# Three chunks instead of two in the tail of each output projection, and the first turn moved ahead of the last tile

**Profiler page.** How to read it: one execution, slowest core, us unless ns; L and a number is a source line. 1 busy time by engine, 2 the same in 40 slices (tenths; PEclk the granted TensorE clock), 3 DMA queues, 4 the chain that set the end, 5 groups by cost and what they waited for, 6 DMA issues and landing times.

```text
span 2433.9 us, 26205 instructions
## 1 busy us (share of the span) xinstructions
PE 2354.9 (97%) x11108; PEld 1938.3 (80%) x11108; DVE 835.0 (34%) x910; ACT 447.4 (18%) x712; POOL 1283.4 (53%) x734
## 2 busy tenths in 40 slices
PE   7999999999989999999999999999899999999999
PEld 6888888788768888888888888778657788888887
DVE  2323103576534333203333203420568733323013
ACT  2111003222313111003111102111257111111011
POOL 4666665654015666665666665666100456666654
PEclk9999999999679999999999999999889999999999
DMA  4333332221002333322333332233000222333332
GB/s 158 101 96 95 96 97 76 87 76 55 9 27 87 95 97 102 96 95 75 99 95 95 98 101 75 91 95 97 27 1 1 65 91 87 95 98 101 105 94 71
DMA packets 55580, 201.06 MB, mean 83 GB/s; under 512 B 6408, under 2 KB 6536, under 8 KB 55336
## 3 DMA queue, kind: packets, MB, share of 16 engines
q1 hardware_dynamic: 53712, 193.62, 25.6%
q10 hardware_dynamic: 1752, 5.77, 0.6%
HBM read 197.27 MB, written 2.10 MB: 82 GB/s over the span
## 4 chain that ended last, share of the span: by engine, by line
PE 69%; DVE 4%; ACT 2%; issue 0%; DMA 0%; DVEq 0%; ACTq 0%
PE psum L340 13%; PE psum L342 13%; PE psum L341 13%; PE psum L400 6%; PE psum L402 6%; PE psum L401 6%; PE psum L478 2%; PE psum L821 1%; ACT junk L1035 1%; PE psum L813 1%; PE psum L438 1%; PE psum L850 1%; PE psum L592 1%; PE psum L959 1%; PE psum L960 1%; PE psum L961 1%
## 5 line engine op out<-in xcount | busy, mean ns | idle before, releaser
L322 POOL TENSOR_SCALAR w_hi<-w_raw 128x1024 fp32r<-128x1024 f32 (+1 forms) x365 | 394.6, 1081 | 1103.7 <-PE psum L342 602.5
L324 POOL TENSOR_TENSOR w_lo<-w_raw,w_hi 128x1024 fp32r<-128x1024 f32 (+1 forms) x365 | 889.2, 2436 | 30.4
L340 PE MATMUL psum<-u_hi,w_hi 128*128 128x512 f32 (+1 forms) x2072 | 790.8, 382 | 13.3 <-DVE u_lo L1432 4.7
L341 PE MATMUL psum<-u_hi,w_lo 128*128 128x512 f32 (+1 forms) x2072 | 786.7, 380 | 0.0
L342 PE MATMUL psum<-u_lo,w_hi 128*128 128x512 f32 (+1 forms) x2072 | 786.6, 380 | 0.0
L340 PEld LDWEIGHTS psum<-u_hi,w_hi 128*128 128x128 f32 x2072 | 390.3, 188 | 90.4 <-issue 7.0
L342 PEld LDWEIGHTS psum<-u_lo,w_hi 128*128 128x128 f32 x2072 | 390.2, 188 | 73.7
L341 PEld LDWEIGHTS psum<-u_hi,w_lo 128*128 128x128 f32 x2072 | 390.4, 188 | 73.1 <-issue 0.5
L400 PE MATMUL psum<-w_hi,hidden_hi 128*128 128x512 f32 x768 | 298.8, 389 | 0.0
L401 PE MATMUL psum<-w_lo,hidden_hi 128*128 128x512 f32 x768 | 298.8, 389 | 0.0
L402 PE MATMUL psum<-w_hi,hidden_lo 128*128 128x512 f32 x768 | 298.8, 389 | 0.0
(11 more groups left out here) (261 smaller groups left out, 1781.3 us busy)
## 6 DMA issues: line engine op xcount, KB each, us to landing
w_raw<-in_ffn_in SPq DMA_DIRECT2D x176, 512.0 KB, 3.5
w_raw<-in_ffn_out SPq DMA_DIRECT2D x88, 512.0 KB, 3.5
w_raw<-in_proj_in SPq DMA_DIRECT2D x34, 512.0 KB, 3.4
w_raw<-in_mix_in SPq DMA_DIRECT2D x29, 512.0 KB, 3.5
w_raw<-in_embed SPq DMA_DIRECT2D x10, 512.0 KB, 3.5
w_raw<-in_mix_out SPq DMA_DIRECT2D x8, 512.0 KB, 3.5
w_raw<-in_branch SPq DMA_DIRECT2D x8, 512.0 KB, 3.5
w_raw<-in_proj_out SPq DMA_DIRECT2D x8, 512.0 KB, 3.6
```

The lines of the kernel that those rows point to most:

```text
L322: pool.tensor_scalar(hi, raw, 1.0, 1.0, ALU.mult, ALU.mult).then_inc(k.w_split, 1)
L324: pool.tensor_tensor(lo, raw, hi.bitcast(F32), ALU.subtract).then_inc(k.w_split, 1)
L340: pe.matmul(out, hi[:, cols], xhi, start=first, stop=False)
L341: pe.matmul(out, lo[:, cols], xhi, start=False, stop=False)
```

**Starting point.**

- time, median of 3 runs: 2435.29 us (2433.66 to 2435.42)
- the profiled execution: time, span: 2435.29 us, 2433.9 us
- TensorE matmul busy: 2354.9 us (97%)
- GpSimd busy: 1283.4 us (53%)
- VectorE busy: 835.0 us (34%)
- ScalarE busy: 447.4 us (18%)
- mean granted TensorE clock: 0.974 of full speed

**Computes.**

```python
def swiglu_ffn(x, w_in, w_out):
    gate, up = jnp.split(x @ w_in, 2, axis=-1)
    return (jax.nn.silu(gate) * up) @ w_out

# the first block; the second adds the layers' outputs without norm_post
x = x + 0.5 * rms_norm(swiglu_ffn(rms_norm(x, norm_pre[l, 0]), ffn1_w_in[l], ffn1_w_out[l]), norm_post[l, 0])
mixed = token_mixer(rms_norm(x, norm_pre[l, 1]), w_mix_in[l], ...)
x = x + rms_norm(mixed, norm_post[l, 1])
x = x + 0.5 * rms_norm(swiglu_ffn(rms_norm(x, norm_pre[l, 2]), ffn2_w_in[l], ffn2_w_out[l]), norm_post[l, 2])
```

**Patch.**

`TAIL` goes from 2 to 3. The tail waits once, ahead of its first matmul, for the split and the activations of the last chunk; within a tile the loop over halves is now outside that over chunks. The release of the tail's chunks (`w_used`) comes with the second half of the last tile. The turn of tile 0 for the next layer moves from `pe_enter` (and `pe_embed`) into the tail, between tile 2 and tile 3; only the kernel's very first entry still has it in `pe_enter`.

```diff
-TAIL = 2
+TAIL = 3
...
 def pe_enter(k, s, name):
 
-    pe_turn_tile(k, s, 0)
+    if s == 0:
+        pe_turn_tile(k, s, 0)
     pe_turn_tile(k, s, 1)
     pe_turn_tile(k, s, 2)
     pe_dense_half(k, s, name, 0, CHUNK_BANK[0], 0)
...
         m.then_inc(k.w_used, 1)
-
-    tail = list(range(count - TAIL, count))
-    steps = [(0, tail), (1, tail), (2, tail), (3, tail)]
-    for step, (i, part) in enumerate(steps):
-        for kk in part:
-            n, hi, lo = k.pair(name, kk)
-            if step == 0:
-                pe.wait_ge(k.w_split, 2 * n + 2)
-                ready(kk)
-            for h in range(2):
+    tail = range(count - TAIL, count)
+    pe.wait_ge(k.w_split, 2 * NUMBER[name, count - 1] + 2)
+    ready(count - 1)
+    for i in range(NT):
+        if i == NT - 1:
+            pe_turn_tile(k, st + 1, 0)
+        for h in range(2):
+            for kk in tail:
+                n, hi, lo = k.pair(name, kk)
                 m = pe_out_tile(k, i, kk, hi, lo, xhi, xlo, h, kk == count - 1)
-            if i == NT - 1:
-                m.then_inc(k.w_used, 1)
-        if step < 3:
+                if i == NT - 1 and h:
+                    m.then_inc(k.w_used, 1)
+        if i < NT - 1:
             m.then_inc(k.y_ready, 1)
...
-    pe_turn_tile(k, 6, 0)
     pe_turn_tile(k, 6, 1)
     pe_turn_tile(k, 6, 2)
```

**Forecast.** The prediction took TensorE to set the pace almost everywhere, busy for 97% of the span. Its sum was 2435.3 + 23.5 (waits for the last chunk's split) - 4 (earlier norms) = 2455 us, range 2447 to 2461.

**Effect.** New time over old: 1.012, so slower.

The changed kernel takes 2461.27 us (median of 4 runs, 2458.97 to 2469.06) against 2434.47 us of the kernel before (4 runs): 1.012 times the time, 95% interval 1.0092 to 1.0148. It is 26.8 us slower; the profiled execution has a span of 2463.3 us, 29.4 us more than before.

A forecast was written before the change was run, and what follows sets the result against it.

The forecast's parts named there:

- The wait: At the tail's start in six output projections: TensorE stands still for the last chunk's split, 3.9 us each, 23.5 us more.
- The time given back by the earlier norms: At the stage ends: shorter waits for the diagonals, about 1.2 us in each of the first three stages, 4 us in all.
- The release of three pairs at the end: At the stage's end: the next stage's first chunk is split about 2.5 us after the end, in time; no cost.

**Why the prediction was too low.**

The direction was right, the size was not: 2455 us were forecast, about 20 us more than before, with 2461 as the upper bound, and 2461.27 us measured, 26.8 us more. The median is 0.27 us past the bound, and two of the four executions lie under it (2458.97 and 2459.02 us); but the forecast lacks a term, which is named below. The main cause of the slowdown is that the tail of three chunks, with three pairs of split buffers, waits at its start for its last chunk: that chunk's pair is released by the matmul just ahead of the tail, so TensorE stands still while GpSimd splits the chunk, and then runs at half clock for some matmuls. That wait alone, put into the kernel before, made it 29.6 us slower (1.0128 times); with the third chunk left out, or with the wait moved behind 12 matmuls of the tail, the time was that of the kernel before (2434.71 and 2435.22 against 2436.25 us).

- **The wait.** Forecast as six times 3.9 us, 23.5 us (6 x 3.9 is 23.4), counted from where TensorE's next matmul would have started. Measured: six idle times of 3.7 us, 22.1 us in all. Counted as in the forecast it is 3.84 us each: 4.07 us from the last matmul's start (1120.83) to the next (1124.90), less the usual 0.227 us. Right in place, number and size.
- **The time given back by the earlier norms.** Forecast as 4 us, all in the first three stages. Measured: the waits for the diagonals fell from 27.0 to 22.6 us, and the waits for the low part of the activations in the last three stages by 0.3 us each. About 5 us net, so right within 1 us, though the last three stages did give a little (1.67 to 1.33 us in the third feed-forward layer), where nothing had been expected.
- **The release of three pairs at the end.** Forecast as harmless. TensorE never waited for the next stage's first chunks, and the kernel that keeps the late release but waits for each chunk in its place was not slower.
- **The missing term.** The sum took a wait of 3.9 us to cost 3.9 us, with TensorE at full clock behind it. It was not: in all six stages the matmuls behind the wait ran at half clock (a granted clock of 0.51 in the stretch from 1124.90 to 1128.41 us), and 6 to 14 matmuls started 0.43 instead of 0.23 us apart. These are 67 matmuls and 13.4 us. TensorE's busy time rose from 2354.9 to 2366.4 us with the same 11108 matmuls, 11.5 us. That is a net figure, as other stretches at half clock differ between the two profiled executions, in both directions: 8 matmuls at the entry of the embedding ran at half clock in the kernel before (2373.0 to 2376.4 us) and none in the changed kernel, and at the second mixer's first long wait (2.5 us in both) it was the other way round. Waits and busy time make 22.1 - 5 + 11.5 = 28.6 us of the 29.4 us between the two profiled spans. Without the 11.5 us the 26.8 us would be about 15 us and the time inside the range; this term, put at nothing, is the step that failed. The kernel before with nothing but the wait added shows that it belongs to the wait: the clock fell in all six places there too, and TensorE's busy time rose by 9.0 us. In the kernel that waits behind 12 matmuls of the tail, for 1.0 us each time, the clock fell at none of the six waits.
- **What could have been seen beforehand.** The kernel before runs at full clock through the output projections of the feed-forward layers (1.00 from 1380 to 1497 us), where TensorE does not wait. In its first mixer it waits 4.03 us, and 13 matmuls behind that start 0.43 us apart, at half clock (the third number from the end of the last line):

```profile
469.59 0.80 PE L340 MATMUL psum<-u_hi,w_hi 128*128 128x512 f32 x1 [4.03 <-DVE work L1527]
...
471.04 0.63 PE L340 MATMUL psum<-u_hi,w_hi 128*128 128x512 f32 x1
471.47 0.63 PE L341 MATMUL psum<-u_hi,w_lo 128*128 128x512 f32 x1
```

```profile
469.59:475.21 5.62, 5.62 (x13) 4.46 (x14) 5.62 (x5) 0.85 (x1) 2.44 (x2) 0.50 0.48 160
```

A change that puts a wait of nearly that length into a stretch at full clock needs a term for the clock next to the wait.

**What to carry to other kernels.**

A block that holds as many buffers as the ring has, and waits for all of them at its start, exposes the whole production of the last one: count the buffers against the block before looking at what the block wins. If the block is wanted, let each wait stand at its own first use; here that hid 2.7 of 3.7 us and the clock loss with it, though the kernel was then no faster than before (2435.22 against 2436.25 us). To a new wait of several us in a dense stretch of TensorE add the matmuls that then run at half clock: here that raised the busy time by about half of the wait again (11.5 us on 22.1 us, and 9.0 us where the wait was put in alone).

**What the runs showed of the hardware.**

TensorE's clock fell to half at each of the 12 waits of 3.7 us in the two kernels that had them (between 1.6 us before the end of the wait and 1.2 us behind it), and at none of the six waits of 1.0 us. The length of the slow stretch varied within one execution, from 6 to 14 matmuls of 512 columns in the changed kernel.

At waits of about 2 us it went either way, and the length of the wait alone does not say which. In the kernel with the rest of the change and a tail of two chunks, the third feed-forward layer and the second mixer both end with the turns, a wait of 2.05 us, and the same matmuls behind it. The clock fell to half behind the first and not behind the second (stretches from the end of each wait):

```profile
1504.99 0.36 PE L340 MATMUL psum<-u_hi,w_hi 128*128 128x256 f32 x1 [2.05 <-DVE u_lo L1431]
```

```profile
1504.99:1509.63 4.64, 4.63 (x26) 4.64 (x27) 2.05 (x5) 1.68 (x4) 0.85 (x1) 0.63 0.40 132
```

```profile
2001.74 0.36 PE L340 MATMUL psum<-u_hi,w_hi 128*128 128x256 f32 x1 [2.05 <-DVE u_lo L1431]
```

```profile
2001.74:2006.00 4.26, 4.26 (x36) 4.26 (x37) 2.04 (x5) 1.67 (x4) 0.86 (x1) 1.00 0.46 143
```
